# Key tokens' projection as plain float32 products, latent norms folded into the up-projection, output banks signalled one by one

**Profiler page.** How to read it: one execution, slowest core, us unless ns; L and a number is a source line. 1 busy time by engine, 2 the same in 40 slices (tenths; PEclk the granted TensorE clock), 3 DMA queues, 4 the chain that set the end, 5 groups by cost and what they waited for, 6 DMA issues and landing times. The chain is left out here.

```text
span 877.1 us, 14019 instructions; the slowest of 8 cores (862.6 to 877.1 us)
## 1 busy us (share of the span) xinstructions
PE 741.4 (85%) x4952; PEld 651.7 (74%) x4952; DVE 559.2 (64%) x1173; ACT 455.6 (52%) x945; POOL 281.7 (32%) x270
## 2 busy tenths in 40 slices
PE   3858977586788789899959999999989797699997
PEld 2848954354146657698949999999976686699996
DVE  3469679787979984432458666657544752367776
ACT  4695535455489894664326464545422172144442
POOL 0255275276200042700240323222212620435442
PEclk9988987788768988999878999999999987799999
DMA  8962410200000000200736464555205122799991
GB/s 224 308 211 74 109 51 0 77 1 1 9 1 0 1 1 6 92 1 1 235 101 238 151 212 163 199 171 190 61 1 169 45 97 74 261 325 332 325 322 69
DMA packets 38214, 107.65 MB, mean 123 GB/s; under 512 B 4976, under 2 KB 14848, under 8 KB 37376
## 3 DMA queue, kind: packets, MB, share of 16 engines
q1 hardware_dynamic: 38144, 106.75, 36.8%
HBM read 106.19 MB, written 0.52 MB: 122 GB/s over the span
## 5 line engine op out<-in xcount | busy, mean ns | idle before, releaser
L2320 POOL TENSOR_TENSOR ffn_down_lo<-stage,ffn_down_hi 128x1024 fp32r<-128x1024 f32 x44 | 106.1, 2411 | 189.1 <-ACT ffn_down_hi L2261 188.6
L2267 ACT ACTIVATE ffn_gate_acc<-ffn_gate_psum,cols 128x256 f32<-128x256 f32 (+1 forms) x44 | 22.5, 511 | 114.2 <-PE ffn_gate_psum L156 75.2
L2361 DVE TENSOR_TENSOR ffn_hidden_parts<-ffn_hidden,ffn_hidden_parts 128x256 fp32r<-128x256 f32 (+1 forms) x44 | 75.7, 1720 | 7.0 <-ACT ffn_hidden_parts L2280 7.0
L2331 DVE TENSOR_TENSOR ffn_gate_lo<-stage,ffn_gate_hi 128x1024 fp32r<-128x1024 f32 x22 | 26.9, 1225 | 53.4 <-ACT ffn_gate_hi L2261 53.4
L154 PE MATMUL ffn_gate_psum<-ffn_xn_hi,ffn_gate_hi 128*128 128x258 f32 x176 | 51.8, 294 | 3.9 <-DVE ffn_xn_lo L2348 3.8
L156 PE MATMUL ffn_gate_psum<-ffn_xn_hi,ffn_gate_lo 128*128 128x258 f32 x176 | 50.9, 289 | 0.0
L155 PE MATMUL ffn_gate_psum<-ffn_xn_lo,ffn_gate_hi 128*128 128x258 f32 x176 | 50.6, 288 | 0.0
L154 PE MATMUL ffn_up_psum<-ffn_xn_hi,ffn_up_hi 128*128 128x258 f32 x176 | 50.0, 284 | 0.0
L155 PE MATMUL ffn_up_psum<-ffn_xn_lo,ffn_up_hi 128*128 128x258 f32 x176 | 49.8, 283 | 0.0
L156 PE MATMUL ffn_up_psum<-ffn_xn_hi,ffn_up_lo 128*128 128x258 f32 x176 | 49.8, 283 | 0.0
L154 PE MATMUL ffn_y<-ffn_hidden_parts,ffn_down_hi 128*128 128x256 f32 x176 | 49.5, 281 | 0.0
(11 more groups left out here) (407 smaller groups left out, 2430.5 us busy)
## 6 DMA issues: line engine op xcount, KB each, us to landing
stage<-in_w_up SPq DMA_DIRECT2D x88, 512.0 KB, 5.9
stage<-in_w_down SPq DMA_DIRECT2D x44, 512.0 KB, 6.5
index_xk<-in_x_keys SPq DMA_DIRECT2D x4, 1024.0 KB, 12.0
global_causal<-in_w_in SPq DMA_DIRECT2D x32, 128.0 KB, 4.4
stage<-in_e_w_out SPq DMA_DIRECT2D x8, 512.0 KB, 5.3
stage<-in_o_w_out SPq DMA_DIRECT2D x8, 512.0 KB, 5.5
global_scores<-in_x_rows SPq DMA_DIRECT2D x6, 512.0 KB, 10.4
stage<-in_o_w_in SPq DMA_DIRECT2D x24, 128.0 KB, 3.3
```

The costliest lines, as they stand in the source:

```text
L2267: act_.activation(acc[kind][:, k % 2], values(kind, k)[:, HALO:n], ACT.Identity, bias=column(kind, None, k), scale=column(kind, TAPS - 1, ...
L2320: pool.tensor_tensor(lo["down"][:, k % RING["down"]], raw["down"][:, k % RAW], hi["down"][:, k % RING["down"]].bitcast(F32), ALU.subtract) ...
L2331: dve.tensor_tensor(lo[kind][:, r], raw[kind][:, k % RAW], hi[kind][:, r].bitcast(F32), ALU.subtract)\
L2361: dve.tensor_tensor(act_lo[:, r], hidden[:, k % 2], act_hi[:, r].bitcast(F32), ALU.subtract)\
```

**Old kernel.**

| | us |
|---|---|
| median of 2 runs | 879.91 (876.78 to 883.04) |
| profiled execution, its own time | 878.97 |
| its span on the slowest core (core 2) | 877.1 |
| spans of the 8 cores | 862.6 to 877.1 |

**Reference program.**

```python
h = rms_norm(x, e_norm[i]) @ e_w_in[i]
q_lat, kv_lat, k_rope, bq, bk, bv, iq, ik, iw = jnp.split(h, even_points, axis=-1)
...
q = (rms_norm(q_lat, qa_norm) @ w_qb).reshape(b, s, MLA_HEADS, MLA_NOPE + MLA_ROPE)
kv = (rms_norm(kv_lat, kva_norm) @ w_kvb).reshape(b, s, MLA_HEADS, MLA_NOPE + MLA_V)
...
def conv_ffn(x, g, w_up, conv_w, conv_b, w_down):
    h = rms_norm(x, g) @ w_up
    ...
    gate, up = jnp.split(acc, 2, axis=-1)
    return (jax.nn.silu(gate) * up) @ w_down
```

**Patch.** The key tokens' weights stay float32: ScalarE scales them in place by the norm gains, chunk by chunk, and each product of a key tile (8 per tile, 64 in all) is one plain float32 matmul; nothing of the keys' x is split. All four quarters of x have a buffer of their own, so that no load of x waits. The order of the loads changes: weights and x in alternate pieces first, x of the query tokens and the first query weights ahead of the rows 6 to 10. The split of the query tokens' x stands one tile earlier in the order, and eight buffers instead of six take their weights. The latents are no longer scaled on GpSimd: the gains go into the up-projection's weights as they are split, and the reciprocal norms into the reading of the up-projection's banks; all low parts of these weights are made by VectorE, between tiles. In the feed-forward blocks each bank of the output signals when its last product is done, where one signal stood for all.

```diff
--- before.py
+++ after.py
-N_COLS = COL_CONV_W + 2 * TAPS * 2 * FC
+COL_KVA_NORM = COL_CONV_W + 2 * TAPS * 2 * FC
+COL_QA_NORM = COL_KVA_NORM + KV_LAT // P
+N_COLS = COL_QA_NORM + Q_LAT // P
 
 GAINS = (("e_dsa_qnorm", HD), ("e_dsa_knorm", HD), ("e_idx_knorm", HD), ("e_mla_qnorm", QW), ("e_mla_knorm", QW),
-         ("e_qa_norm", Q_LAT), ("e_kva_norm", KV_LAT), ("o_qnorm", HD), ("o_knorm", HD), ("o_sinks", QH))
+         ("o_qnorm", HD), ("o_knorm", HD), ("o_sinks", QH))
 N_GAINS = sum(n for _, n in GAINS)
 
 KEY_PARTS = ((1568, HD), (928, HD), (992, HD), (256, KV_LAT), (384, K_PE))
 IN_GROUPS = [KEY_PARTS, ((1056, 256),), ((1312, 256),), ((0, Q_LAT), (1632, 8)), ((416, 256),), ((672, 256),)]
-IN_AHEAD = 6
+IN_AHEAD, IN_WIDTH = 8, 264
...
-        xk = ph.sbuf("xk", [P, 2, DC, QT])
-        xk_hi, xk_lo = ph.sbuf("xk_hi", [P, 2, DC, QT], F32R), ph.sbuf("xk_lo", [P, 2, DC, QT], F32R)
+        xk, w_keys = ph.sbuf("xk", [P, QUARTERS, DC, QT]), ph.sbuf("w_keys", [P, DC, KEY_COLUMNS])
...
-        proj = Projection(core, ph, COL_E_NORM, [t[f"w_in{g}"] for g in range(len(IN_GROUPS))],
-                          [(g, key_tokens(b) if g == 0 else local_tokens(b)) for g, b in order], banks,
-                          [causal_flat[:, i * KEY_COLUMNS:(i + 1) * KEY_COLUMNS] for i in range(IN_AHEAD)])
+        proj = Projection(core, ph, COL_E_NORM, [t[f"w_in{g}"] for g in range(1, len(IN_GROUPS))],
+                          [(g - 1, local_tokens(b)) if g else None for g, b in order], banks,
+                          [causal_flat[:, i * IN_WIDTH:(i + 1) * IN_WIDTH] for i in range(IN_AHEAD)])
...
-        PARTS_AT, SQUARE_AT = {1: 2, 3: 3}, {1: 1, 3: 2, 5: 3, 6: 4, 7: 5}
-        LOCAL_AT = 6
-
-        QUERIES_AT = proj.first[5] + 1
-        lat_averaged, lat_rooted, lat_scaled = ph.sem("lat_averaged"), ph.sem("lat_rooted"), ph.sem("lat_scaled")
-        lat_rstd = ph.sbuf("lat_rstd", [P, 2 * SB + NB])
+        SQUARE_AT = {1: 1, 3: 2, 5: 3, 6: 4, 7: 5}
+        LOCAL_AT, FIRST_CHUNKS = 5, 6
+
+        QUERIES_AT = proj.first[4] + 1
+        lat_averaged = ph.sem("lat_averaged")
 
         GROUPS_AT = {}
-        for g in range(1, len(IN_GROUPS)):
-            at = proj.first[g - 1] if g > 1 else 4
-            GROUPS_AT[at], GROUPS_AT[at + 1] = (g, range(proj.ahead)), (g, range(proj.ahead, DC))
+        for g in range(len(IN_GROUPS) - 1):
+            at = proj.first[g - 1] if g else 6
+            GROUPS_AT[at], GROUPS_AT[at + 1] = (g, range(FIRST_CHUNKS)), (g, range(FIRST_CHUNKS, DC))
...
-                def load_x(i):
-                    if i >= 2:
-                        sp.wait_ge(x_lo, i - 1)
-                    sp.dma_start(xk[:, i % 2].rearrange("p c s -> p (c s)"), t["x_keys"][i]).then_inc(x_loaded[i % 2], 16)
+                def load_x(i, chunks=slice(0, DC), loaded=None):
+                    sp.dma_start(xk[:, i, chunks].rearrange("p c s -> p (c s)"),
+                                 t["x_keys"][i][:, chunks.start * QT:chunks.stop * QT]).then_inc(loaded or x_loaded[i], 16)
+
+                def load_keys_weights(i):
+                    sp.dma_start(w_keys[:, 2 * i:2 * i + 2], t["w_in0"][:, 2 * i:2 * i + 2]).then_inc(w_keys_loaded[i], 16)
 
                 def load_row(b):
                     if b >= len(x_rows):
                     sp.dma_start(x_rows[b % len(x_rows)], src).then_inc(row_loaded[b % len(x_rows)], 16)
 
                 sp.dma_start(core.cols[:, :], t["cols"]).then_inc(cols_loaded, 16)
-                load_x(0)
-                for u in range(proj.ahead):
-                    proj.load(sp, u)
+                load_keys_weights(0)
+                load_x(0, slice(0, DC // 2))
+                load_keys_weights(1)
+                load_x(0, slice(DC // 2, DC), x_rest_loaded)
+                load_keys_weights(2)
+                load_keys_weights(3)
                 load_x(1)
-                for u in range(proj.ahead, DC):
-                    proj.load(sp, u)
                 load_row(0)
                 load_row(1)
                 sp.dma_start(core.gains[:, :], t["gains"]).then_inc(consts_loaded, 16)
                 sp.dma_start(core.rope[:, :, :, :], t["rope"]).then_inc(consts_loaded, 16)
+                load_x(2)
                 sp.dma_start(core.ident[:, :], t["ident"]).then_inc(consts_loaded, 16)
-                load_x(2)
                 load_row(2)
                 load_row(3)
                 load_x(3)
-                for u in range(DC, DC + proj.ahead):
-                    proj.load(sp, u)
                 load_row(4)
                 load_row(5)
                 sp.dma_start(core.xT[:, :, :], t["x_local"]).then_inc(local_loaded, 16)
-                load_row(6)
-                load_row(7)
-                for u in range(DC + proj.ahead, DC * len(IN_GROUPS)):
+                for u in range(DC):
                     proj.load(sp, u)
-                    if u % 2 and u < DC + proj.ahead + 6:
-                        load_row(SB + (u - DC - proj.ahead) // 2)
+                for b in range(6, SB + NB):
+                    load_row(b)
+                for u in range(DC, DC * (len(IN_GROUPS) - 1)):
+                    proj.load(sp, u)
                 sp.dma_start(core.valid[:, :], t["valid"]).then_inc(local_loaded, 16)
                 sp.dma_start(same_token[:, :], t["same_token"]).then_inc(halo_loaded, 16)
-                sp.wait_ge(heads.copied, heads.copied_by[proj.last[3] + 1])
+                sp.wait_ge(heads.copied, heads.copied_by[proj.last[2] + 1])
                 for tok in range(HALO):
                     sp.dma_start(halo_iw[8 * tok:8 * tok + 8, :], iw[FIRST + tok:FIRST + tok + 1, 0, :]).then_inc(halo_loaded, 16)
                 for c in (DC - 2, DC - 1):
-                    proj.wait_split(sp, len(IN_GROUPS) - 1, c)
+                    proj.wait_split(sp, len(IN_GROUPS) - 2, c)
                 sp.dma_start(causal_flat[:, :], t["causal"]).then_inc(causal_loaded, 16)
                 sp.wait_ge(local_loaded, 32)
 
             @block.tensor
             def _(pe):
+                def keys_product(b):
+                    if b % 2 == 0:
+                        pe.wait_ge(x_loaded[b // 2], 16)
+                    for c in range(DC):
+                        if b == 0:
+                            pe.wait_ge(w_keys_scaled, c + 1)
+                            if c == DC // 2:
+                                pe.wait_ge(x_rest_loaded, 16)
+                        ins = pe.matmul(proj.bank(b)[:, 0:KEY_COLUMNS], xk[:, b // 2, c, b % 2 * P:(b % 2 + 1) * P],
+                                        w_keys[:, c, :], start=c == 0, stop=c == DC - 1)
+                    ins.then_inc(proj.ready, 1)
+
                 for tile, (g, b) in enumerate(order):
-                    if g == 0 and b % 2 == 0:
-                        pe.wait_ge(x_lo, b // 2 + 1)
                     if tile == KEYS_LAG:
                         pe.wait_ge(consts_loaded, 48)
                     if tile == SB:
                             pe.wait_ge(loc_lo_done[half], 1)
                     if tile >= len(banks):
                         heads.wait_taken(pe, tile - len(banks))
-                    proj.tensor(pe, tile)
+                    if g:
+                        proj.tensor(pe, tile)
+                    else:
+                        keys_product(b)
...
-                def split_x(i):
-                    if i >= 2:
-                        act.wait_ge(proj.ready, 2 * (i - 1))
-                    act.wait_ge(x_loaded[i % 2], 16 * (i // 2 + 1))
-                    act.activation(xk_hi[:, i % 2], xk[:, i % 2], ACT.Copy).then_inc(x_hi, 1)
-
...
-                split_x(0)
                 act.wait_ge(cols_loaded, 16)
-                proj.split_hi(act, 0)
-                split_x(1)
+                for c in range(DC):
+                    act.wait_ge(w_keys_loaded[c // 2], 16)
+                    act.activation(w_keys[:, c], w_keys[:, c], ACT.Copy, scale=core.cols[:, COL_E_NORM + c:COL_E_NORM + c + 1])\
+                       .then_inc(w_keys_scaled, 1)
                 square_rows(0)
                 for tile in range(T):
-                    if tile in PARTS_AT:
-                        split_x(PARTS_AT[tile])
...
-                    ins = pool.tensor_tensor(lat_rstd[:, at:at + n], lat_mean[:, at:at + n], core.minus_half[:, 0:n], ALU.pow)
-                ins.then_inc(lat_rooted, 1)
-                pool.wait_ge(lat_rooted, 1)
-                pool.tensor_tensor(kv_lat[:, :, :], kv_lat[:, :, :], each(lat_rstd[:, 0:SB], KV_LAT), ALU.mult).then_inc(lat_scaled, 1)
-                pool.tensor_tensor(q_lat[:, :, :], q_lat[:, :, :], each(lat_rstd[:, 2 * SB:], Q_LAT), ALU.mult).then_inc(lat_scaled, 1)
-                pool.wait_ge(lat_scaled, 2)
-                pool.tensor_tensor(kv_lat[:, :, :], kv_lat[:, :, :], spread(core.gain["e_kva_norm"], SB), ALU.mult)
+                    pool.tensor_tensor(lat_rstd[:, at:at + n], lat_mean[:, at:at + n], core.minus_half[:, 0:n], ALU.pow)
```

(101 more changed lines are left out.)

1 line of the change is left out of this document (removed).

**Estimate beforehand.** The prediction took the key stage to be bound by loads, then a ScalarE chain, not TensorE, and VectorE to pace the latent stage; 9 + 1.2 - 2.5, about 8 us less than 879.9, gave 872 us, 8 in 10 between 862 and 881.

**After the run.** Faster: a run takes 0.96% less time than it did.

The kernel after takes 873.47 us (median of 43 runs) against 879.16 us (median of 42 runs) before. The ratio is 0.9904, with a 95% interval from 0.9886 to 0.9922: about 8.4 us faster.

A forecast was written before the change was run, and what follows sets the result against it.

The forecast's parts named there:

- The key projection: Key stage: products start earlier without splits of x, query tiles start at 62 to 67 us; 7 to 12 us saved, say 9.
- the start of the query tiles before: Kernel before, key stage: tiles 6 and 7 come behind the split of the query x, query tiles at about 74 us.
- the saving: Key stage: GpSimd ends the split by 58 to 60 us instead of 68.66; 7 to 12 us saved, say 9.
- Plain float32 products: Key projection on TensorE: about 0.63 us for 352 columns, 40 us for 64 products, ending by about 50 us.
- The latent stage: Stage from 161 to 215 us: VectorE gains GpSimd's low parts and slightly dearer bank reads; 2 to 3 us lost.
- The bank signals: Feed-forward ends: first of two adds overlaps the last products; 0.6 us there, about as much in the other blocks together.
- The strongest way to the other side: Key stage: float32 products at clock near 0.66 take 60 us, query tiles no earlier, latent stage loses 3 us; 884 us.

**Why the prediction was right, and where it wasn't.**

The forecast was 872 us, between 862 and 881; the kernel took 873.47 us. By the ratio 8.4 us were saved, where about 8 were forecast. That the total came out was luck: the piece forecast at 9 us brought next to nothing, and 6.4 us came from a stage for which nothing was forecast.

**The main cause of the gain** is that GpSimd no longer scales the latents while VectorE adds the scores. The score stage fell from 36.7 to 30.3 us. With the folding of the norms alone taken out of the kernel after, it took 36.6 us again; with only the key tokens' part put back it stayed at 30.5 us; with four multiplications on GpSimd added whose results nobody reads, in places where it had idled, it took 36.7 us on undisturbed cores. Before, single adds of a median of 751 ns took up to 2773 ns, and the eight that ran beside the scalings took 12.33 us. This matches the Trainium skill, page "SBUF — State Buffer", section "Who interferes with whom": a VectorE instruction with two inputs in SBUF contends with a GpSimd instruction that reads SBUF, and whichever comes second waits for the whole of the other. The trace agrees, as the add of two SBUF operands was held for up to 2.1 us. The prediction had no term for this. It let the change act on the first 75 us, on the latent stage and on the ends of the feed-forward blocks, and so put the score stage, out of which the scalings were taken, at nothing without a reason. The four scalings stood there with 8.57 us of GpSimd's time beside the one engine that sets that stage's pace.

**The key projection, forecast at 9 us, is worth next to nothing.** With it alone put back to the split form the undisturbed cores took 861.5 us on the mean against 861.4 us, and the slowest core of a run about 1.4 us more. Two steps failed. First, the start of the query tiles before was put at about 74 us, behind two more key tiles. In fact all key products were done by 60.05 us on the slowest core, and TensorE started the query tiles at 68.8 us there, directly after GpSimd's half of the split of the query tokens' x ended at 68.66, and at 63.6 to 64.4 us on three of the others (67.3 on the mean). The rows it went by were those of the slowest core, and they show no start of a query tile. Second, the saving was booked at about the time by which the split ends earlier, 9 us. The split did end at 59.5 us as forecast, and the tiles did start within the forecast 62 to 67 us, at 65.5. But on the mean of the cores the split ended 7.6 us earlier than before and the tiles started only 1.7 us earlier. Before, they started 0.1 to 0.2 us after the split's end on every core; now they start 6.0 to 6.1 us after it on every core. In between lies a chain that starts with the same split: GpSimd takes up the reciprocal norms of two rows only behind it, at 59.59 us, ScalarE waits for these, then makes six high parts of weights and takes a key tile, and reaches at 64.66 us the copy of transposed keys for which TensorE has stood 14.3 us. The split itself began no earlier than 51.66 us because ScalarE waited 6.08 us, to 49.35, for a row of x that now loads behind the query tokens' x and weights. The part moved all cores to 65.0 to 66.2 us; so it brought the late cores forward by 3 to 5 us and set the early ones back by 2. Even the mean gain doesn't last: against the kernel with only this part put back, the score stage begins 1.3 us earlier, and the latent stage ends 0.2 us earlier. Where the 1.1 us between go wasn't tested.

**Plain float32 products**: 0.63 us each was forecast, and that TensorE wouldn't be the bound; it was 41.2 us for 64, 0.64 us each, at the full clock to 45 us, with the last one done at 50.8 us. This held.

**The latent stage**: 2 to 3 us lost was forecast, 3.4 us was measured (54.0 to 57.4 us). The low parts on VectorE take 0.61 us for 384 columns and 0.75 us for 512, and its 128x256 bank reads rose from 421 to 481 ns by a factor of their own for each token. With the fold alone taken out of the kernel after, the stage took 55.9 us, so only 1.5 us came back. With only the key tokens' part put back it took 56.6 us. So the fold costs 1.5 to 2.6 us, near the forecast, and the rest comes with the key tokens' part; the reason wasn't found.

**The bank signals**: 1.2 us was forecast, about 2.9 us was measured. With the signals alone the first feed-forward block took 196.7 instead of 198.7 us, and the end of the last one 4.8 instead of 5.4 us. The size was taken from the last block, with two adds of 1.29 us together, and carried over to the first; there eight adds of together 2.74 us wait for the last product, and 2.1 us of them now run beside products. In the kernel after the end takes 4.1 us. The further 0.7 us come with the key tokens' part: with only that part put back the end takes 4.8 us again, on the mean of the cores. Why was not tested.

The strongest way to the other side, products at a lowered clock that hold the query tiles back, did not come: the clock was 1.00 over the key products up to 45 us. In another run of the same kernel two cores had a clock of 0.81 from 30 to 45 us, and their query tiles started at 63.1 and 64.6 us all the same.

The stages as measured, in one execution of each kernel: -1.7 (start of the query tiles) - 6.4 (score stage) + 3.4 (latent stage) - 2.2 (first feed-forward block) - 1.3 (end) = -8.2 us. In the same two executions the mean span of the cores fell by 9.2 us, from 869.8 to 860.5; the 1.0 us left over lies between these stages, most of it from the end of the latent stage to the output projection, where the cores of one run differ by up to 8 us. Over all undisturbed cores the mean fell by 7.1 us (868.5 to 861.4). By the same measure the fold is worth 4.6 us, the bank signals 2.9 us and the key tokens' part nothing that can be told from its scatter.

**What to carry to other kernels.**

Work on GpSimd is not free because nobody waits for its result: if it reads SBUF beside VectorE instructions with two SBUF operands, compare their longest duration with their median, and if it stands out, count the overlap against VectorE's stage. Read the event that starts a stage, on several cores, before a gain is booked on it. When work on one in-order engine is moved forward, ask what else stands behind it in that engine's order, and who waits for that. A signal for each bank is worth as many adds as stood behind the last product.

**What wasn't expected of the hardware.**

Besides the held adds: with the key tokens' loads as before, most neighbouring cores start the query tiles 4 to 5 us apart (64.5 and 69.1, 64.5 and 69.2, 67.2 and 63.6, 68.2 and 64.3 us in one run), and either of the two can be the late one. With the new order of loads and no load of x waiting for a split, all eight lie within 1.2 us in one run and within 3.3 us in another. Why was not tested. And from the end of the latent stage to the first product of the output projection the cores take 201.6 to 209.9 us before and 201.6 to 207.0 us after, in one run each, so that the slowest core's time hides changes of 1 to 2 us which the stages show plainly.
